# Later modulation turns and earlier weight splits around the output projection of a two-block transformer kernel

## The chip, the cores and the metric

The kernel runs on one core of one Trainium2 chip. The metric is the device time of one execution in microseconds (us). Engines are named as the profile names them: PE is TensorE (PEld its weight loads), DVE is VectorE, ACT is ScalarE, POOL is GpSimd, and SP is the engine that issues almost all DMAs (SPq in the rows).

## The reference

One token sequence of 256 positions and 1024 features goes through two layers of a first block and one layer of a second block. The change touches the layers of the first block only:

```
for l in range(2):
    mod = silu(c) @ w_mod[l] + b_mod[l]          # 6 x 1024 values
    shift1, scale1, gate1, shift2, scale2, gate2 = split(mod)
    h = rms_norm(x, norm1) * (1 + scale1) + shift1
    y_pool, y_nsa = pool_mixer(...), nsa_mixer(...)   # from h @ w_in
    mix = concat(y_pool, y_nsa) @ w_out
    x = x + gate1 * mix
    h2 = rms_norm(x, norm2) * (1 + scale2) + shift2
    x = x + gate2 * (square(relu(h2 @ w_ff1)) @ w_ff2)
```

All weights are float32. The output is compared as float32 too, so each float32 matrix product is made from three passes over a high and a low half.

## The kernel before, in words

**Weights.** The weight matrices lie in 1 MB panels (128 partitions x 2048 values). SP loads panel k of a layer into one of six raw slots (`load`, L338), ACT copies it rounded into one of four high slots (`split_hi`, L405), DVE subtracts to get the low half in place (`split_lo`, L411), and PE multiplies with both. A slot is free again when PE has finished the panel (`split_free`). In each layer of the first block panels 8 and 9 (`L_POOL`) are the part of `w_out` for the pooled features, panels 10 and 11 (`L_ATT`) the part for attention, and panels 12 and up (`L_FF`) the feed-forward weights in the order up, up, down, up, down and so on.

**Modulation.** `mod` is a product of one vector with a large matrix. It isn't made on PE: SP loads units of 1 MB of `w_mod` into two buffers (`load_mod`, L345, waits until the unit before the last has been used), DVE multiplies four slices of a unit by a column of the activated `c` and sums them (`dve_mod`, L1043), and two units make a pair. PE then sums a finished pair over the partitions (`pe_mod`, L508). A layer's units are worked off in numbered turns, `mod(0)` to `mod(11)` in `dve_layer` and `mod(0)` to `mod(5)` in `pe_layer`: PE's `mod(n)` needs the turns 2n and 2n+1 of DVE. In layer 0 all twelve turns do work. In layer 1 turns 8 to 11 and PE's `mod(4)` and `mod(5)` are empty. The other units are worked off in the feed-forward stage.

**Order.** The engines run program order, written out by hand. Near the change it is, for PE (`pe_layer`, L676 to L705): the last attention products and transposes between quarters of panels 8 and 9; then the first half of panel 10, `mod(3)`, its second half; the first half of panel 11, `mod(4)`, its second half; the sum of squares of the columns 0 to 3 of the new x (`pe_norm_sum`, L518), `mod(5)`, that of columns 4 to 7; then the feed-forward stage. For ACT (L986 to L998): the high copies of the attention output (`mixed`), `split_hi` of panels 11 to 13 among them, the squares of columns 0 to 3, `split_hi` of panel 14, the squares of columns 4 to 7, then the root and the scaling of the norm. For DVE it is the list that the diff changes, ending in the eight updates of x (L1287), the norm (L1073, L1078) and the feed-forward steps. For SP it is the list of `sp_layer`, in which `gate_mod(n)` loads the unit for turn n in layer 0 and for turn n in layer 1 where there is one; it waits for turn n-2, and what stands behind it in the list waits with it.

Of the kernel before, what the change touches and what calls it, by code (L numbers as in the profile page):

```python
# [96 lines left out]
def build(nc, a, out, layers=DEPTH):  # L97
# [8 lines left out]
    with ctx:  # L106
# [190 lines left out]
        def slot(k):  # L297
            return k % SPLIT
# [9 lines left out]
        def place(m, k):  # L308

            return divmod(4 * (m.c if isinstance(m, Turn) else m) + k, RING_W)  # L310

        def w_raw(m, k):
            return raw[:, place(m, k)[1], :]

        def w_lo(m, k):
            return ring_w[:, place(m, k)[1], :]
# [21 lines left out]
        def load(sp, m, k):  # L338

            n, at_slot = place(m, k)  # L340
            if n:
                sp.wait_ge(split_free, SPLIT + 4 * m + k - RING_W + 1)
            sp.dma_start(w_raw(m, k), a["panels"][4 * m + k]).then_inc(raw_ready[at_slot], 16)

        def load_mod(sp, l, u):  # L345

            sp.wait_ge(mod_used, MOD_PANELS * l + u + 1)
            sp.dma_start(modw[:, u % 2, :], a["modw"][MOD_PANELS * l + u]).then_inc(modraw[u % 2], 16)

        def sp_layer(sp, l, ahead):  # L350

            m = 11 * l

            def gate_mod(n):

                if n + 4 * (l > 0) < 12:
                    load_mod(sp, l, 8 + n + 4 * (l > 0))

            gate_mod(0)
            gate_mod(1)  # L360
            load(sp, m, 6)
            load(sp, m, 7)
            gate_mod(2)
            load(sp, m, 8)
            gate_mod(3)
            load(sp, m, 9)
            gate_mod(4)
            load(sp, m, 10)
            gate_mod(5)
            load(sp, m, 11)  # L370
            load(sp, m, 12)
            gate_mod(6)
            load(sp, m, 13)
            gate_mod(7)
            gate_mod(8)
            gate_mod(9)
            load(sp, m, 14)
            load(sp, m, 15)
            gate_mod(10)
            gate_mod(11)  # L380
            load(sp, m, 16)
            load(sp, m, 17)
            load_mod(sp, l, 20)
            load_mod(sp, l, 21)
            for k in (18, 19, 20, 21):
                load(sp, m, k)
            with sp.Fori(0, FF_PASSES) as i:
                for n in range(1, 4):
                    mm = Turn(i, m + n)
                    load(sp, mm, 18)  # L390
                    for mp in range(2):
                        if ahead:

                            u = MOD_PANELS * l + 20 + 2 * n + mp + 6 * i
                            sp.wait_ge(mod_used, u + 1)
                            sp.dma_start(modw[:, mp, :], a["modw"][u]).then_inc(modraw[mp], 16)
                        load(sp, mm, 19 + mp)
                    load(sp, mm, 21)
            e = m + FF_STEPS // 2 - 1
            for u in (34, 35) if ahead else (22, 23):  # L400
                load_mod(sp, l, u)
            for k in (18, 19, 20, 21):
                load(sp, e, k)
# [7 lines left out]
        def split_lo(dve, m, k):  # L411

            dve.wait_ge(hi_done, 4 * m + k + 1)
            nc.vector.tensor_tensor(w_lo(m, k), w_raw(m, k), w_hi[slot(k)][:, :].bitcast(F32),  # L414
                                    ALU.subtract).then_inc(lo_done, 1)
# [627 lines left out]
        def dve_mod(dve, pair, o, half):  # L1043

            dve.wait_ge(modraw[half], 16 * pair if not isinstance(pair, int) or pair else 16)
            unit = modw[:, half, :].rearrange("p (b k n) -> p b k n", b=2, k=4)
            for kc in range(4 * half, 4 * half + 4):
                if kc == 4:

                    dve.wait_ge(mod_used, 2 + 2 * pair + 1)  # L1050
                elif kc:
                    dve.wait_ge(mod_links, 6 * pair + kc - (kc > 4))
                src, c = unit[:, :, kc % 4, :], cact[:, kc:kc + 1]
                if kc == 0:
                    ins = nc.vector.tensor_scalar(o, src, c, None, ALU.mult)
                else:
                    ins = nc.vector.scalar_tensor_tensor(o, src, c, o, ALU.mult, ALU.add)  # L1057
                ins.then_inc(mod_used if kc % 4 == 3 else mod_links, 1)

        def dve_modc(dve, done, count, c0, bias, pair):  # L1060

            dve.wait_ge(macc_free, 2 + 2 * pair + 2)
            n = bias.shape[1]
            c1 = c0 - 48 if c0 >= 48 else c0
            nc.vector.tensor_tensor(modc[:, c1:c1 + n], bank[7][:, MOD_AT + c0:MOD_AT + c0 + n], bias, ALU.add).then_inc(done, 1)
            dve.wait_ge(done, count)
# [14 lines left out]
        def dve_layer(dve, l, link, ahead):  # L1081
            m = 11 * l
# [4 lines left out]
            def mod(turn):  # L1087

                n = turn // 2
                pair = 12 * l + n + (6 if l else 4)  # L1090
                if pair < 12 * l + 10:
                    if turn % 2 == 0:
                        dve.wait_ge(macc_free, 2 * pair + (0 if n else 2))
                    dve_mod(dve, pair, maccs[(n + 1) % 2], turn % 2)
# [48 lines left out]
            def weigh(un):  # L1143

                bp, u = un // 4, un % 4
                bi, tt = u // 2, u % 2
                o = bank[4 + u % 2][:, 0:390].rearrange("p (s d) -> p s d", s=6)
                f, t = fac[:, un % 2, :], o_kinds[un % 3]
                dve.wait_ge(pv_full, 8 * l + un + 1)
                link(nc.vector.reciprocal(f, o[:, :, 64]))  # L1150
                link(nc.vector.tensor_tensor(pairs(f), pairs(f), win(gts[:, :, :].rearrange("p t n -> p (t n)"), 0, P, [[1, 3], [12, 2]], 24 * tt + 3 * (2 * bp + bi)), ALU.mult))
                nc.vector.tensor_tensor(t, o[:, :, 0:64], f.unsqueeze(2).to_broadcast([P, 6, 64]), ALU.mult).then_inc(gfree[u % 2], 1)
                dve.wait_ge(gfree[u % 2], 9 * l + (8 + 6 * bp + u) // 2 + 2)
                if un >= 3:
                    dve.wait_ge(tr_full, 8 * l + un - 2)
                nc.vector.tensor_reduce(o_sum[un % 3], t.rearrange("p (k g) d -> p (g d) k", k=3), AX.X, ALU.add).then_inc(o_ready, 1)
# [3 lines left out]
            def mixed(b):  # L1160

                dve.wait_ge(mix_his, 4 * l + b + 1)
                nc.vector.tensor_tensor(mix_lo[:, 4 + b, :], bank[6][:, 0:T], mix_hi[:, 4 + b, :].bitcast(F32), ALU.subtract).then_inc(mix_los, 1)
# [96 lines left out]
            weigh(2)  # L1260
            weigh(3)
            mixed(0)
            mod(6)
            mixed(1)
            for g in range(4):

# [6 lines left out]
            weigh(5)  # L1273
            split_lo(dve, m, 11)
            weigh(6)
            mod(7)
            mixed(2)
            weigh(7)
            mixed(3)
            mod(8)  # L1280
            mod(9)
            for kc in range(KC):
                if kc % 4 == 0:
                    dve.wait_ge(out_rows, 2 * l + kc // 4 + 1)
                if kc % 4 == 2:
                    used(L_ATT + kc // 4)
                nc.vector.scalar_tensor_tensor(x[:, kc, :], bank[kc // 2][:, (kc % 2) * T:(kc % 2 + 1) * T], modc[:, 16 + kc:17 + kc], x[:, kc, :],  # L1287
                                               ALU.mult, ALU.add).then_inc(x_ready, 1)
                if kc == 1:
                    split_lo(dve, m, 12)  # L1290
                if kc == 3:
                    mod(10)
                    mod(11)
                    if l:
                        split_lo(dve, m, 13)
            if l == 0:
                split_lo(dve, m, 13)
            dve_modc(dve, modc_ready, 3 * l + 3, 24, lc[:, LC_BM + 8:LC_BM + 24], 12 * l + 9)
            link(nc.vector.scalar_tensor_tensor(gcol[:, KC:2 * KC], modc[:, 32:40], 1.0, lc[:, LC_N2:LC_N2 + KC], ALU.add, ALU.mult))
            dve_norm(dve, 2 * l + 1, KC, 24)  # L1300
            split_lo(dve, m, 14)
            dve_ff(dve, m, L_FF, 16 * l, l=l, mods="ahead" if ahead else "tail")

            if ahead:
# [1039 lines left out]
```

## Time and profile before

| | |
|---|---|
| runs | 1331.53, 1335.06, 1339.7 us, median 1335.06 |
| the profiled execution's own time | 1331.53 us |
| its span, first to last instruction | 1329.4 us |
| mean granted clock of PE | 0.966 of full |
| PE busy | 1241.3 us, 93% |
| DVE busy | 933.6 us, 70% |
| ACT busy | 620.7 us, 47% |
| DMA | 247.84 MB, 186 GB/s over the span |

The profile is one execution; the rows below are from it. The 2.1 us between its span and its own time lie around the first and the last instruction. In a timeline a row is one run of equal instructions: its start, how long it lasts, engine and line of the kernel, and in square brackets how long the engine had been idle and what ended that.

### The profile page before, as it was taken

What the parts mean: (1) busy time and instruction counts of PE and PEld (TensorE: products, weight loads), DVE (VectorE), ACT (ScalarE), POOL (GpSimd) and SP (SyncE); (2) the same over time, 40 slices, a digit from 0 to 9 for tenths busy, and PEclk for the clock granted to TensorE, in tenths of its full rate; (3) what the DMA queues carried; (4) which work ended last, traced back from release to release, by engine and by line L of the source; (5) the groups of instructions that cost most, each with busy time, mean ns of one, the idle gap of its engine ahead of it and who ended that gap; (6) DMA issues with size and microseconds to landing.
All of it is one profiled execution on the core that took longest, in us unless ns stands there. A gap on an engine that the chain in (4) does not pass through costs nothing.

```text
span 1329.4 us, 21440 instructions
## 1 busy us (share of the span) xinstructions
PE 1241.3 (93%) x8834; PEld 1140.5 (86%) x8834; DVE 933.6 (70%) x1223; ACT 620.7 (47%) x828; POOL 48.2 (4%) x54
## 2 busy tenths in 40 slices
PE   6699999999999999999999998998889997999997
PEld 6688879998988888999998987886779986899996
DVE  5888787768879885855557469878865554755553
ACT  2444344444443624444444443488875523544432
POOL 1004000000000320000000000000000000000000
PEclk8799999999989999999999998999989988999999
DMA  9752366667666315455555532446644442455520
GB/s 379 300 228 96 130 250 242 234 255 282 246 242 246 135 64 201 159 187 179 181 219 207 190 127 95 158 162 228 224 177 148 175 159 95 159 191 189 181 105 32
DMA packets 43631, 247.84 MB, mean 186 GB/s; under 512 B 4160, under 2 KB 12368, under 8 KB 15520
## 3 DMA queue, kind: packets, MB, share of 16 engines
q1 hardware_dynamic: 43104, 244.57, 49.8%
q0 software_dynamic: 448, 2.14, 0.4%
q8 instruction: 59, 0.97, 0.3%
q14 instruction: 20, 0.16, 0.0%
HBM read 245.58 MB, written 1.11 MB: 186 GB/s over the span
## 4 chain that ended last, share of the span: by engine, by line
PE 70%; DVE 16%; DMA 7%; ACT 4%; issue 3%; SPq 0%; POOL 0%; DVEq 0%; ACTq 0%
PE bank L419 14%; PE bank L421 14%; PE bank L420 14%; PE bank L722 11%; PE bank L723 5%; DMA arena<-in_modw 5%; DVE ring_w L414 4%; PE bank L805 2%; DVE macc L1057 2%; DVE arena L1958 1%; PE bank L846 1%; DVE arena L1057 1%; ACT w_hi L409 1%; DMA arena<-dscr 1%; PE bank L514 1%
## 5 line engine op out<-in xcount | busy, mean ns | idle before, releaser
L414 DVE TENSOR_TENSOR ring_w<-raw,w_hi 128x2048 fp32r<-128x2048 f32 x170 | 389.4, 2294 | 159.3 <-ACT w_hi L409 158.6
L409 ACT ACTIVATE w_hi<-raw 128x2048 fp32r<-128x2048 f32 x170 | 323.9, 1909 | 139.7 <-PE bank L421 123.0
L722 PE MATMUL bank<-act,w_hi 128*128 128x512 f32 x768 | 281.8, 408 | 17.1 <-DVE arena L1340 5.9
L419 PE MATMUL bank<-act,w_hi 128*128 128x256 f32 x800 | 236.4, 295 | 8.8 <-DVE act L1078 7.2
L419 PE MATMUL bank<-ff_hi,w_hi 128*128 128x256 f32 (+1 forms) x816 | 230.9, 283 | 1.0 <-issue 1.0
L421 PE MATMUL bank<-ff_hi,ring_w 128*128 128x256 f32 (+1 forms) x816 | 231.3, 283 | 0.0
L420 PE MATMUL bank<-ff_lo,w_hi 128*128 128x256 f32 (+1 forms) x816 | 231.3, 283 | 0.0
L420 PE MATMUL bank<-act,w_hi 128*128 128x256 f32 x800 | 228.8, 286 | 0.0
L421 PE MATMUL bank<-act,ring_w 128*128 128x256 f32 x800 | 228.5, 286 | 0.0
L723 PE MATMUL bank<-act,ring_w 128*128 128x256 f32 x768 | 218.1, 284 | 0.0
L722 PEld LDWEIGHTS bank<-act,w_hi 128*128 128x128 f32 x768 | 146.5, 191 | 57.1 <-issue 10.9
L419 PEld LDWEIGHTS bank<-act,w_hi 128*128 128x128 f32 x800 | 155.5, 194 | 18.4 <-issue 16.6
L419 PEld LDWEIGHTS bank<-ff_hi,w_hi 128*128 128x128 f32 x816 | 156.0, 191 | 3.1 <-issue 1.1
L420 PEld LDWEIGHTS bank<-act,w_hi 128*128 128x128 f32 x800 | 156.2, 195 | 0.1
L420 PEld LDWEIGHTS bank<-ff_lo,w_hi 128*128 128x128 f32 x816 | 156.2, 191 | 0.0
L421 PEld LDWEIGHTS bank<-ff_hi,ring_w 128*128 128x128 f32 x816 | 156.2, 191 | 0.0
L421 PEld LDWEIGHTS bank<-act,ring_w 128*128 128x128 f32 x800 | 155.8, 195 | 0.0
L723 PEld LDWEIGHTS bank<-act,ring_w 128*128 128x128 f32 x768 | 148.5, 193 | 0.0
L1012 ACT ACTIVATE arena<-bank 128x256 f32<-128x256 f32 x96 | 36.6, 382 | 153.7 <-PE bank L723 153.3
L1057 DVE SCALAR_TENSOR_TENSOR macc<-arena,cact,macc 128x512 f32<-128x512 f32 x105 | 78.8, 751 | 3.3
L419 PE MATMUL bank<-mix_hi,w_hi 128*128 128x256 f32 x256 | 75.2, 294 | 3.2 <-DVE mix_lo L2104 3.2
L420 PE MATMUL bank<-mix_lo,w_hi 128*128 128x256 f32 x256 | 73.4, 287 | 0.0
(324 smaller groups left out, 1695.2 us busy)
## 6 DMA issues: line engine op xcount, KB each, us to landing
raw<-in_panels SPq DMA_DIRECT2D x170, 1024.0 KB, 4.8
arena<-in_modw SPq DMA_DIRECT2D x48, 1024.0 KB, 6.8
mixf<-dscr SPq DMA_DIRECT2D x8, 512.0 KB, 4.3
arena<-dscr SPq DMA_DIRECT2D x8, 512.0 KB, 4.9
mixf<-dscr SPq DMA_DIRECT2D x8, 256.0 KB, 5.7
arena<-dscr SPq DMA_DIRECT2D x8, 256.0 KB, 6.1
cst<-in_cst SPq DMA_DIRECT2D x1, 1251.5 KB, 7.8
arena<-in_x SPq DMA_DIRECT2D x1, 1024.0 KB, 5.1
```

The source lines that it names most:

```text
L409: nc.scalar.activation(w_hi[slot(k)][:, :], w_raw(m, k), ACT.Copy).then_inc(hi_done, 1)
L414: nc.vector.tensor_tensor(w_lo(m, k), w_raw(m, k), w_hi[slot(k)][:, :].bitcast(F32), ALU.subtract).then_inc(lo_done, 1)
L419: nc.tensor.matmul(o, wh, xh, start=start, stop=False, skip_group_check=skip)
L420: nc.tensor.matmul(o, wh, xl, start=False, stop=False, skip_group_check=skip)
L421: return nc.tensor.matmul(o, wl, xh, start=False, stop=stop, skip_group_check=skip)
L514: last = nc.tensor.matmul(bank[7][:, bass.ds(col + 2 * n + c, 1)], src[:, n, c * P:(c + 1) * P], ones[:, 0:1], start=True, stop=True)
L722: nc.tensor.matmul(bank[4 + c][:, :], wh[:, s:s + P], act2[:, kc, :, :], start=kc == 0, stop=False)
L723: last = nc.tensor.matmul(bank[4 + c][:, 0:T], wl[:, s:s + P], act_hi[:, kc, :], start=False, stop=kc == KC - 1)
L805: mm = lambda o, w, x, first=False, last=False: nc.tensor.matmul(o, w, x, start=first, stop=last, skip_group_check=True)
L846: last = nc.tensor.matmul(o[:, s:s + 65], pt[2 * g + br][:, c], vt[:, 0, 2 * br + g, :], start=True, stop=tt == 0)
L1012: nc.scalar.activation(fr[par][:, c * T:(c + 1) * T], bank[4 + c][:, T:2 * T], ACT.Copy).then_inc(ff_cross, 1)
L1057: ins = nc.vector.scalar_tensor_tensor(o, src, c, o, ALU.mult, ALU.add)
```

## The change

On SP the loads of panels 14 and 15 now stand ahead of `gate_mod(8)`, that of panel 16 ahead of `gate_mod(10)`, and that of panel 17 ahead of `gate_mod(11)`. On DVE the turns 6 and 7 move from between the attention work to behind its end (`mixed(3)`). Each of them is followed by the low split of a feed-forward panel, 12 and 13, which stood among and behind the updates of x. The low split of panel 14 moves from behind the norm to behind the fourth update, ahead of turn 10. Turn 11 moves from between the fourth and the fifth update to behind the eighth. PE and ACT keep their instructions and their order. No instruction is added or dropped.

```diff
@@ -372,14 +372,14 @@
             gate_mod(6)
             load(sp, m, 13)
             gate_mod(7)
+            load(sp, m, 14)
+            load(sp, m, 15)
             gate_mod(8)
             gate_mod(9)
-            load(sp, m, 14)
-            load(sp, m, 15)
+            load(sp, m, 16)
             gate_mod(10)
+            load(sp, m, 17)
             gate_mod(11)
-            load(sp, m, 16)
-            load(sp, m, 17)
             load_mod(sp, l, 20)
             load_mod(sp, l, 21)
             for k in (18, 19, 20, 21):
@@ -1260,7 +1260,6 @@
             weigh(2)
             weigh(3)
             mixed(0)
-            mod(6)
             mixed(1)
             for g in range(4):
 
@@ -1273,10 +1272,13 @@
             weigh(5)
             split_lo(dve, m, 11)
             weigh(6)
-            mod(7)
             mixed(2)
             weigh(7)
             mixed(3)
+            mod(6)
+            split_lo(dve, m, 12)
+            mod(7)
+            split_lo(dve, m, 13)
             mod(8)
             mod(9)
             for kc in range(KC):
@@ -1286,19 +1288,13 @@
                     used(L_ATT + kc // 4)
                 nc.vector.scalar_tensor_tensor(x[:, kc, :], bank[kc // 2][:, (kc % 2) * T:(kc % 2 + 1) * T], modc[:, 16 + kc:17 + kc], x[:, kc, :],
                                                ALU.mult, ALU.add).then_inc(x_ready, 1)
-                if kc == 1:
-                    split_lo(dve, m, 12)
                 if kc == 3:
+                    split_lo(dve, m, 14)
                     mod(10)
-                    mod(11)
-                    if l:
-                        split_lo(dve, m, 13)
-            if l == 0:
-                split_lo(dve, m, 13)
+            mod(11)
             dve_modc(dve, modc_ready, 3 * l + 3, 24, lc[:, LC_BM + 8:LC_BM + 24], 12 * l + 9)
             link(nc.vector.scalar_tensor_tensor(gcol[:, KC:2 * KC], modc[:, 32:40], 1.0, lc[:, LC_N2:LC_N2 + KC], ALU.add, ALU.mult))
             dve_norm(dve, 2 * l + 1, KC, 24)
-            split_lo(dve, m, 14)
             dve_ff(dve, m, L_FF, 16 * l, l=l, mods="ahead" if ahead else "tail")
 
             if ahead:
```

## Rows read from the trace of the kernel before

**Rows 1.** The page: busy time, share of the span and instructions of each engine.

```profile
PE 1241.3 (93%) x8834; PEld 1140.5 (86%) x8834; DVE 933.6 (70%) x1223; ACT 620.7 (47%) x828; POOL 48.2 (4%) x54
```

**Rows 2.** Waits of 138 to 215 us: who for whom, total, times, longest (us).

```profile
PE bank L842 <- DVE mix_lo L1268: 1.0, 1, 1.0
```

**Rows 3.** Timeline of PE, layer 0: start, duration, line, operation, shapes, count.

```profile
167.70 0.95 PE L514 MATMUL bank<-cst,macc 128*128 128x1 f32 x8
...
174.34 0.95 PE L514 MATMUL bank<-cst,arena 128*128 128x1 f32 x8
178.11 1.89 PE L521 MATMUL bank<-arena,cst 128*128 128x256 f32 x8
179.84 0.95 PE L514 MATMUL bank<-cst,macc 128*128 128x1 f32 x8
180.65 1.97 PE L521 MATMUL bank<-arena,cst 128*128 128x256 f32 x8
```

**Rows 4.** Timeline of DVE, layer 0, same columns.

```profile
140.12 2.33 DVE L1057 SCALAR_TENSOR_TENSOR macc<-arena,cact,macc 128x512 f32<-128x512 f32 x3
...
155.00 3.11 DVE L1057 SCALAR_TENSOR_TENSOR macc<-arena,cact,macc 128x512 f32<-128x512 f32 x4
...
162.20 0.43 DVE L1163 TENSOR_TENSOR mix_lo<-bank,mix_hi 128x256 fp32r<-128x256 f32 x1 [0.84 <-ACT mix_hi L938]
162.54 0.48 DVE L1055 TENSOR_SCALAR arena<-arena,cact 128x512 f32<-128x512 f32 x1
163.05 5.54 DVE L1057 SCALAR_TENSOR_TENSOR arena<-arena,cact 128x512 f32<-128x512 f32 x7
168.51 0.87 DVE L1287 SCALAR_TENSOR_TENSOR x<-bank,modc,x 128x256 f32<-128x256 f32 x2
169.30 2.28 DVE L414 TENSOR_TENSOR ring_w<-raw,w_hi 128x2048 fp32r<-128x2048 f32 x1
...
178.43 1.65 DVE L1287 SCALAR_TENSOR_TENSOR x<-bank,modc,x 128x256 f32<-128x256 f32 x4
...
183.69 0.88 DVE L1073 SCALAR_TENSOR_TENSOR arena<-x,gcol,rs 128x256 f32<-128x256 f32 x2 [1.12 <-ACT rs L866]
```

**Rows 5.** Timeline of ACT, layer 0: two squares, then a high split.

```profile
172.18 0.81 ACT L871 ACTIVATE arena<-x 128x256 f32<-128x256 f32 x2 [2.35 <-DVE x L1287]
172.90 1.90 ACT L409 ACTIVATE w_hi<-raw 128x2048 fp32r<-128x2048 f32 x1
```

**Rows 6.** Timeline of SP's DMA issues, layer 0 (start and issue time).

```profile
165.01 0.33 SPq L343 DMA_DIRECT2D raw<-in_panels  x1
...
178.30 0.33 SPq L343 DMA_DIRECT2D raw<-in_panels  x1
```

**Rows 7.** DMA issues of 160 to 166 us: count, KB each, us to landing.

```profile
raw<-in_panels SPq DMA_DIRECT2D x1, 1024.0 KB, 4.7
arena<-in_modw SPq DMA_DIRECT2D x1, 1024.0 KB, 6.8
```

**Rows 8.** Stretches: us; busy PE, PEld, DVE, ACT, POOL; PE clock, DMA share, GB/s.

```profile
61.00:62.60 1.60, 0.00 (x0) 0.00 (x0) 1.60 (x2) 0.00 (x0) 0.00 (x0) 1.00 0.81 159
...
63.00:66.00 3.00, 3.00 (x15) 3.00 (x16) 2.89 (x7) 0.47 (x1) 0.00 (x0) 0.50 1.01 426
...
144.00:149.00 5.00, 4.64 (x36) 4.26 (x36) 2.69 (x7) 2.06 (x2) 0.00 (x0) 1.00 0.46 187
...
528.00:534.00 6.00, 6.00 (x19) 4.18 (x18) 5.82 (x13) 2.91 (x7) 0.00 (x0) 0.53 0.54 223
```

**Rows 9.** Timeline of PE ahead of layer 0, at a granted clock of 0.50.

```profile
39.56 1.87 PE L514 MATMUL bank<-cst,arena 128*128 128x1 f32 x8 [4.51 <-DVE arena L1057]
```

**Rows 10.** Timeline of PE, layer 1: the same places as rows 3.

```profile
511.48 0.95 PE L514 MATMUL bank<-cst,macc 128*128 128x1 f32 x8
521.00 3.62 PE L521 MATMUL bank<-arena,cst 128*128 128x256 f32 x16
```

## The prediction

> **What bounds the kernel now.** I read the page first: PE is busy for 93% of the span [rows 1], so time is lost wherever PE stands still, and won only where it stands still today. Next the waits in the stretch that the diff touches, the end of attention and the output projection. In layer 0, from the last attention products at 138 us to the end of the sums of squares at 182.6 us, PE waits once, for 1.0 us, at 143.4 us for the low halves of L1268 [rows 2]. Layer 1 runs the same program 343.8 us later (511.48 against 167.70) [rows 3, 10]. Then the timelines of PE and DVE side by side. PE reads a finished pair of modulation turns in the middle of panel 10 at 167.7 us [rows 3]; the turns that it needs there, 6 and 7, were finished on DVE at 142.4 and 158.1 us [rows 4], so it doesn't wait. `mod(4)` stands at 174.3 us and needs the turns 8 and 9, finished at 168.6 us [rows 3, 4]. From there PE has no gap up to 182.6 us. Two half panels take (174.3 - 167.7 - 0.8) = 5.8 us, so a half is 2.9 us; a `mod` takes 0.8 us before the next begins [rows 3]. What the reader is to see: in this stretch PE is the bound, and DVE has work that PE will read, done some 10 us ahead.
>
> **What is removed.** Turns 6 (2.9 us) and 7 (3.1 us) leave the attention part. Nobody is helped. The one wait of PE there is for L1268, behind copies of ACT that wait for PE's own matmuls; the last `mixed` of DVE at 162.20 us waits for ACT, which waits for PE's transposes [rows 4]. At most the 1.0 us per layer [rows 2] could come back, 0 at the least. I take 0.
>
> **What DVE does after `mixed(3)`, layer 0.** It begins at 162.6 us in both kernels, since that end hangs on ACT and PE. Durations from rows 4: turn 6 2.9 us, turn 7 3.1 us, a pair of turns 6.0 us (0.5 + 5.5), a low split 2.3 us.
> Turn 6 ends at 165.5, split 12 at 167.8, turn 7 at 170.9, split 13 at 173.2, turns 8 and 9 at 179.2 us.
> Their data: the unit of turn 8 can now be asked for only when turn 6 is done and panel 15 has been issued (165.01 us [rows 6]), so at 165.5 us. A unit issued right behind a panel lands after 6.8 us, one alone after about 4.7 [rows 7]. So turn 8's unit is there at 172.3 us and turn 9's (asked for at 170.9) at 175.6 us, both before they are wanted (173.2 and 176.1 us). That cover is thin, 0.9 and 0.5 us.
> The high copies of panels 12 and 13 come from ACT in time, as it keeps its order.
>
> **What PE waits for, layer 0.** First stall: the first half of panel 10 ends at 167.7, but turn 7 ends at 170.9: 3.2 us. Then `mod(3)` to 171.7 and two halves to 177.5 us. Second stall: `mod(4)` needs turn 9, at 179.2: 1.7 us. Then to 180.0, and the last half to 182.9 us (now 178.1 [rows 3]).
> Behind this waits everything that PE's in-order list holds, and SP: the load of panel 17 needs panel 11 finished (now issued at 178.30 us, at PE's end of panel 11 [rows 6]), and the unit of turn 11 now stands behind it.
>
> **The updates and the norm, layer 0.** Updates 0 to 3 take 1.7 us, to 180.9 us. The low split of panel 14 then waits for the last square (0.4 us) and the high copy behind it on ACT (1.9 us) [rows 5], to 183.2 us, and ends at 185.5. This wait is new: turn 10 and the updates 4 to 7 stand behind it. Turn 10 to 188.4, updates to 190.0 us. Turn 11's unit: 182.9 + 0.4 for the issue + 6.8 = 190.1 us. Turn 11 ends at 193.2 us. Only then can PE run `mod(5)`, and only behind that the second sum of squares. From `mod(5)` to the first instruction of the norm it is 183.7 - 179.8 = 3.9 us now [rows 3, 4]: the norm begins at 197.1 us instead of 183.7: 13.4 us late.
>
> **The clock, layer 0.** Before `mod(5)` PE will have stood still for about 8.5 us (184.7 to 193.2). In the trace such pauses end in a granted clock of 0.50, 1.2 GHz: `mod`'s eight products take 1.87 us instead of 0.95 after a pause of 4.5 us [rows 3, 9], and the four sums of squares, 1.97 us now [rows 3], would take up to twice as long, 1.8 us more. That is 0.9 + 1.8 = 2.7 us more, together 16.1 us. After an early stall (61.0 to 62.6 us holds no matmul) the clock was 0.50 over at least 3 us of work [rows 8]; at half rate that loses 1.6 us. After the first stall I expect the same; in layer 0 the second stall of 1.7 us takes that up, because DVE sets its end.
>
> **Layer 1.** Turns 8 to 11 are empty there. The first stall is the same, 3.2 us (511.5 to 514.7), the second doesn't exist, so the clock's 1.6 us is paid too: every later end of PE moves by 4.8 us. Panel 10 ends at 515.2 + 4.8 = 520.0 and panel 11 at 521.0 + 4.8 = 525.8 us [rows 10]. DVE: split 13 ends at 517.0 (173.2 + 343.8), updates 0 and 1 at 517.9, updates 2 and 3, which want panel 10 finished, at 520.9, then square, high copy and low split of panel 14 at 525.5, the last updates, which want panel 11, at 527.2 and their squares at 527.6 us. PE's eight sums take 3.6 us [rows 10] and end at 529.4 us, still set by PE, since only the last sums want what is ready at 527.6. That is 4.8 us late. With a full clock it is the bare 3.2 us. The new wait for panel 14's split is hidden here under PE's last half panel; without that cover it would cost up to 4.6 us. I take 4.8 us.
>
> **After the norm.** Panel 14's low split no longer stands behind the norm, 2.3 us of DVE. PE doesn't wait for DVE in the first feed-forward steps, so this is worth 0. The feed-forward stage itself keeps its length, and PE is its bound: the shifts of both layers go through to the end. The moved loads gain nothing: panel 14 is asked for when panel 8 is finished, in both orders.
>
> **Sum.** 16.1 + 4.8 = 20.9 us on the profiled execution's own 1331.5 us: 1352.4 us. The median of the runs shown is 3.5 us above that execution, so a median of the changed kernel can lie up to 3.5 us higher; I take some 1 us of it: **1353.5 us**.
>
> **Of the clock, by rule and by row.** The rows show a drop after a pause of some 2 us at 61 us, and none after the 1.0 us at 143.4 us (granted 1.00 from 144 us on [rows 2, 8]). The Trainium skill (TensorE: Matmul & The Clock Gate, Why this matters for your kernels) warns against idle stretches between bursts of matmuls, but of longer ones than my two stalls. By that rule only the long pause ahead of `mod(5)` costs clock. By the rows layer 1 pays 1.6 us more; by the rule it doesn't, and the sum would be 19.3 us instead of 20.9.
>
> **Rivals.**
> (a) Stalls without a drop of the clock. For it: the 1.0 us wait of rows 2 left the clock at 1.00. Against: the drop at 63 us [rows 8]. If the long pause costs nothing either, 13.4 + 3.2 = 16.6 us: 1348 us.
> (b) The transfers come late. The cover of turns 8 and 9 is under 1 us. If units land 2 us later than in rows 7, turns 8, 9 and 11 each slip (about +1, +1 and +2 us), and a long drop of the clock (0.53 over 6 us [rows 8], which loses 3 us of work) adds 1.5 in each layer: 1352.4 + 4 + 3 = 1359 us.
> (c) Not slower: PE doesn't come to stand at `mod(3)`. Place: DVE after `mixed(3)`. It decides if turn 7 is done by 167.7 us, 3.2 us earlier than I work out; that takes a start at 159.4 us. Freed of 6 us of turns, DVE would have to pull the last `weigh` and `mixed` forward. Against: their waits end on ACT and PE [rows 4]. It would bring back at most the 1.0 us of each layer and give 1329.5 us to 1331.5 us.
> (d) Only layer 0's first stall and layer 1's matter, as turns 10 and 11 hide beside PE: 3.2 + 1.7 + 3.2 = 8 us, 1340 us. Against: PE needs only 1.7 us for its first sums while DVE has 12 us of work left.
>
> **Numbers.** Forecast 0.50, (a) 0.20, (b) 0.17, (c) 0.05, (d) 0.08. The forecast's own range is 1349 to 1358 us. The range for 8 in 10 is 1345 to 1361: it takes in (a), and most of (b) with the median's 3.5 us. A change of 1% is 13.4 us, about what a measurement of this kernel can tell from none; the border to slower is 1345 to 1348 us. Slower by over 1%: forecast, (b) and most of (a): 0.85. Within 1%: (d), most of (c) and a rest of (a): 0.13. Faster 0.02.
>
> **What would show it.** In the changed kernel's waits PE should have two new ones at L514 for DVE in layer 0, about 3 and 1.7 us (or less, if the clock fell), a third of some 8 us, and one of 3 us in layer 1. The norm's first L1073 should start near 200 us instead of 183.7, and in layer 1 about 5 us later than that shift alone gives. DVE's split of panel 14 should show an idle time of about 2.3 us for ACT. If PE has no wait at L514, (c) holds. If DVE's turns wait for DMA, (b). If the granted clock stays at 1.00 after the stalls, (a).

## The result, and the profile after

The changed kernel takes 1355.43 us (median of 4 runs, 1354.82 to 1356.13) against 1334.46 us for the kernel before (4 runs, 1331.53 to 1339.7): the ratio is 1.0154, with a 95% interval of 1.0138 to 1.0170. It is slower by 21.0 us. The forecast was 1353.5 us, a range of 1345 to 1361, and 0.85 for slower by over 1%. Its sum was 20.9 us.

The page of the changed kernel, busy time of each engine (compare [rows 1]):

```profile
span 1356.8 us, 21440 instructions
PE 1254.7 (92%) x8834; PEld 1149.8 (85%) x8834; DVE 933.9 (69%) x1223; ACT 621.2 (46%) x828; POOL 48.3 (4%) x54
```

Nothing was added: every engine has as many instructions as before. PE's busy time grows by 13.4 us all the same, as more of its work ran at half clock (mean granted clock 0.957 against 0.966). This profiled execution took 1358.94 us, 3.5 us more than the median, and the profiled one of before 1331.53, 2.9 us less than its median, so the two spans differ by 27.4 us and not by 21; where the extra time lies is told below.

All waits of PE from 140 to 280 us (compare [rows 2]):

```profile
PE bank L514 <- DVE macc L1057: 11.5, 2, 8.7
PE bank L722 <- DVE arena L1336: 3.6, 2, 2.4
PE bank L722 <- DVE act L1078: 2.8, 1, 2.8
PE bank L842 <- DVE mix_lo L1267: 1.0, 1, 1.0
```

The first row is new: L514 is `pe_mod`, and it waits for L1057, the turns. The last row is the old wait of 1.0 us, which the freed DVE did not shorten. The timeline of PE in layer 0 (compare [rows 3]):

```profile
169.44 1.05 PE L514 MATMUL bank<-cst,macc 128*128 128x1 f32 x8 [2.81 <-DVE macc L1057]
177.66 1.01 PE L514 MATMUL bank<-cst,arena 128*128 128x1 f32 x8
181.49 1.89 PE L521 MATMUL bank<-arena,cst 128*128 128x256 f32 x8
192.11 1.87 PE L514 MATMUL bank<-cst,macc 128*128 128x1 f32 x8 [8.74 <-DVE macc L1057]
193.84 3.76 PE L521 MATMUL bank<-arena,cst 128*128 128x256 f32 x8
```

`mod(3)` waits 2.8 us, `mod(4)` doesn't wait, `mod(5)` waits 8.7 us, and it and the four sums behind it take twice as long as in rows 3. The timeline of DVE (compare [rows 4]):

```profile
160.98 0.42 DVE L1163 TENSOR_TENSOR mix_lo<-bank,mix_hi 128x256 fp32r<-128x256 f32 x1 [0.84 <-ACT mix_hi L938]
161.32 0.48 DVE L1055 TENSOR_SCALAR macc<-arena,cact 128x512 f32<-128x512 f32 x1
...
166.28 3.10 DVE L1057 SCALAR_TENSOR_TENSOR macc<-arena,cact,macc 128x512 f32<-128x512 f32 x4
...
172.01 5.55 DVE L1057 SCALAR_TENSOR_TENSOR arena<-arena,cact 128x512 f32<-128x512 f32 x7
177.48 1.65 DVE L1289 SCALAR_TENSOR_TENSOR x<-bank,modc,x 128x256 f32<-128x256 f32 x4
181.42 2.29 DVE L414 TENSOR_TENSOR ring_w<-raw,w_hi 128x2048 fp32r<-128x2048 f32 x1 [2.29 <-ACT w_hi L409]
...
186.39 1.65 DVE L1289 SCALAR_TENSOR_TENSOR x<-bank,modc,x 128x256 f32<-128x256 f32 x4
188.94 3.12 DVE L1057 SCALAR_TENSOR_TENSOR macc<-arena,cact,macc 128x512 f32<-128x512 f32 x4 [0.90 <-DMA arena<-in_modw]
...
198.68 0.88 DVE L1073 SCALAR_TENSOR_TENSOR arena<-x,gcol,rs 128x256 f32<-128x256 f32 x2 [4.28 <-ACT rs L866]
```

In both traces `mixed(3)` (L1163) hangs on ACT with the same 0.84 us of idle time: the stage starts alike, here 1.22 us earlier on the trace's own time (160.98 against 162.20). From it to the first row of the norm (L1073) it is 37.70 us, against 183.69 - 162.20 = 21.49 before. The stage has lost 16.2 us. The chain of waits shows what this hangs on, in order of time:

```profile
181.68 0.33 SPq L343
182.05 6.87 DMA arena<-in_modw
188.94 0.76 DVE macc L1057
...
192.11 1.87 PE bank L514 x8
193.98 3.64 PE bank L521 x8
197.64 0.48 ACT rs L865
```

It reads: PE ends panel 11, SP may issue panel 17, then the unit of turn 11, which lands 6.87 us later; DVE works it off; PE sums it up; only then the sums of squares, the root, the norm.

Layer 1, timeline of DVE:

```profile
526.33 0.42 DVE L1163 TENSOR_TENSOR mix_lo<-bank,mix_hi 128x256 fp32r<-128x256 f32 x1 [0.84 <-ACT mix_hi L938]
...
543.51 2.29 DVE L414 TENSOR_TENSOR ring_w<-raw,w_hi 128x2048 fp32r<-128x2048 f32 x1 [2.29 <-ACT w_hi L409]
...
550.59 0.88 DVE L1073 SCALAR_TENSOR_TENSOR arena<-x,gcol,rs 128x256 f32<-128x256 f32 x2 [2.94 <-ACT rs L866]
```

The same measure gives 24.26 us here and, in the trace of before (505.99 and 525.68), 19.69: 4.6 us lost.

### The profile page after: what moved, and what is told of

It reads as the page before. It is cut to its first block, busy times and chain, and to the rows that moved or that the text cites. A ratio compares the mean times of both kernels' runs of the same rounds, so it can differ in the third digit from the quotient of the medians.

```text
span 1356.8 us, 21440 instructions
## 1 busy us (share of the span) xinstructions
PE 1254.7 (92%) x8834; PEld 1149.8 (85%) x8834; DVE 933.9 (69%) x1223; ACT 621.2 (46%) x828; POOL 48.3 (4%) x54
## 4 chain that ended last, share of the span: by engine, by line
PE 69%; DVE 17%; DMA 7%; issue 3%; ACT 3%; SPq 0%; POOL 0%; DVEq 0%; ACTq 0%
PE bank L419 14%; PE bank L420 13%; PE bank L421 13%; PE bank L722 11%; DMA arena<-in_modw 6%; PE bank L723 5%; DVE ring_w L414 4%; DVE macc L1057 3%; PE bank L805 2%; DVE arena L1954 1%; PE bank L846 1%; DVE arena L1057 1%; DMA arena<-dscr 1%; PE bank L514 1%; PE bank L521 1%
## 5 line engine op out<-in xcount | busy, mean ns | idle before, releaser
L414 DVE TENSOR_TENSOR ring_w<-raw,w_hi 128x2048 fp32r<-128x2048 f32 x170 | 389.4, 2293 | 164.2 <-ACT w_hi L409 163.6
L722 PEld LDWEIGHTS bank<-act,w_hi 128*128 128x128 f32 x768 | 147.9, 193 | 58.9 <-issue 11.6
L419 PEld LDWEIGHTS bank<-act,w_hi 128*128 128x128 f32 x800 | 157.9, 197 | 18.7 <-issue 17.0
L420 PEld LDWEIGHTS bank<-act,w_hi 128*128 128x128 f32 x800 | 158.5, 198 | 0.1
L421 PEld LDWEIGHTS bank<-act,ring_w 128*128 128x128 f32 x800 | 157.9, 197 | 0.0
L723 PEld LDWEIGHTS bank<-act,ring_w 128*128 128x128 f32 x768 | 149.5, 195 | 0.0
L1057 DVE SCALAR_TENSOR_TENSOR macc<-arena,cact,macc 128x512 f32<-128x512 f32 x105 | 78.8, 751 | 4.1 <-DMA arena<-in_modw 0.9
L1336 DVE TENSOR_TENSOR arena<-bank,arena 128x256 f32<-128x256 f32 x96 | 38.6, 419 | 52.4 <-ACT arena L1012 52.4
```

The costliest lines, as they stand in the source:

```text
L419: nc.tensor.matmul(o, wh, xh, start=start, stop=False, skip_group_check=skip)
L420: nc.tensor.matmul(o, wh, xl, start=False, stop=False, skip_group_check=skip)
L421: return nc.tensor.matmul(o, wl, xh, start=False, stop=stop, skip_group_check=skip)
L722: nc.tensor.matmul(bank[4 + c][:, :], wh[:, s:s + P], act2[:, kc, :, :], start=kc == 0, stop=False)
L723: last = nc.tensor.matmul(bank[4 + c][:, 0:T], wl[:, s:s + P], act_hi[:, kc, :], start=False, stop=kc == KC - 1)
L1336: nc.vector.tensor_tensor(fr[par][:, c * T:(c + 1) * T], bank[4 + c][:, 0:T], fr[par][:, c * T:(c + 1) * T], ALU.add).then_inc(ff_sum, 1)
```

## The experiments

The measure used below is that of the last section: from the start of `mixed(3)` to the first instruction of the norm, minus 21.49 us in layer 0 and 19.69 us in layer 1. It is free of what happens elsewhere in an execution, which moves the whole by some us. Each ratio is against runs of the kernel before on the same chip. The stages are read from one profiled execution of each kernel, so their sum and the median's distance needn't agree: by its ratio `mod3_later` lies 18 us above the kernel before (20.4 in the stages), `loads_only` 16 (18.8) and `turns67_back` 9 (11.7), but `fill_pauses` 19 (16.7). The intervals reach some 2 to 4 us to each side. A gain in a stage is therefore shown for the stage, and for the whole kernel only where the ratios differ clearly.

| kernel | layer 0, us | layer 1, us | median, us | ratio, 95% interval |
|---|---|---|---|---|
| changed kernel | 16.2 | 4.6 | 1355.4 | 1.0154 (1.0138 to 1.0170) |
| the same, second trace | 16.4 | 4.6 | 1361.4, 2 runs | 1.0190 (1.0159 to 1.0222) |
| `mod3_later` | 19.4 | 1.0 | 1354.7 | 1.0133 (1.0105 to 1.0162) |
| `fill_pauses` | 13.6 | 3.1 | 1356.0 | 1.0141 (1.0119 to 1.0163) |
| `sp_as_before` | 15.2 | 5.8 | 1356.7 | 1.0153 (1.0135 to 1.0171) |
| `split14_back` | 16.3 | 4.6 | 1355.5 | 1.0140 (1.0122 to 1.0158) |
| `split14_sp_back` | 13.4 | 4.6 | 1352.6 | 1.0129 (1.0106 to 1.0152) |
| `turns67_back` | 11.7 | 0.0 | 1345.0 | 1.0070 (1.0050 to 1.0090) |
| `turns67_split14_back` | 6.0 | 0.0 | 1340.4 | 1.0027 (1.0015 to 1.0040) |
| `turns67_only` | 8.7 | 1.1 | 1347.5 | 1.0072 (1.0053 to 1.0092) |
| `loads_only` | 18.8 | 0.0 | 1351.5 | 1.0119 (1.0101 to 1.0138) |
| `before_filled` | -0.7 | 0.0 | 1334.2 | 0.9990 (0.9978 to 1.0002) |

### PE's stall at mod(3)

`mod3_later`, from the changed kernel:

```diff
             pe_out(pe, m, L_ATT, (0, 8)).then_inc(out_rows, 1)
-            mod(3)
             pe_used(pe, pe_out(pe, m, L_ATT, (8, 16)))
             pe_out(pe, m, L_ATT + 1, (0, 8)).then_inc(out_rows, 1)
+            mod(3)
             mod(4)
```

> The changed kernel, but PE's mod(3) moves from the middle of panel 10 to the middle of panel 11, just ahead of mod(4). Theory (PE's stall on turn 7, and the clock that falls behind it, are what layer 1 pays): layer 1 has no wait at mod(3) any more. Its DVE chain with the split of panel 14 still ends about 1.3 us later than in the kernel before, so layer 1 pays 1.3 us instead of some 4.5. Layer 0 stays as it is, as mod(4) waits for turn 9 in both. Some 3.3 us less than the changed kernel: about 1352 us. Rival (the stall is hidden and the cost of layer 1 is DVE's new order): no difference, 1355 us.

Layer 1 went from 4.6 to 1.0 us; 1.3 was expected, and the rival said 4.6. So PE's stall, with the clock behind it, is what layer 1 pays in the changed kernel. Without it 1.0 us stays: the chain with panel 14's split ends later, and PE's last sums wait 0.76 us for ACT's squares. The whole hardly moved, as layer 0 got worse, which the theory had not foreseen. PE, and then turn 11 on DVE, in layer 0 of this kernel:

```profile
174.84 0.95 PE L514 MATMUL bank<-cst,macc 128*128 128x1 f32 x8
180.24 1.86 PE L514 MATMUL bank<-cst,arena 128*128 128x1 f32 x8 [4.45 <-DVE arena L1057]
```

```profile
194.70 3.11 DVE L1057 SCALAR_TENSOR_TENSOR macc<-arena,cact,macc 128x512 f32<-128x512 f32 x4 [4.05 <-DMA arena<-in_modw]
```

In the changed kernel PE stood still for 2.8 us at `mod(3)` and not at `mod(4)`; here it stands still once, for 4.45 us at `mod(4)`, and behind that `mod(4)` and the last half of panel 11 ran at half clock. Panel 11's end frees SP's load of panel 17, and the unit of turn 11 stands behind that; it is issued at 187.83 us in this trace and turn 11 waits 4.05 us for it. That is the 3.1 us more. A stall costs here through the clock, and then through the queue of SP.

### What the clock costs

`fill_pauses`, from the changed kernel; nobody reads what `fill` writes:

```diff
+            def fill(n):
+                for _ in range(n):
+                    nc.tensor.matmul(bank[5][:, 0:T], ident, cst[:, C_COS:C_COS + T], start=True, stop=True)
...
+            fill(6)
             mod(3)
...
             pe_norm_sum(pe, 2 * l + 1, (0, 1, 2, 3))
+            if l == 0:
+                fill(18)
             mod(5)
```

> The changed kernel with matmuls of constants added that nobody reads (128x256 float32, about 0.43 us each): 6 ahead of mod(3) in both layers, 18 ahead of mod(5) in layer 0, where PE stands still for 2.8 and 8.7 us. The waits end when they did. Theory (the fall of the granted clock costs time on the path): the clock stays at 1.00 through these places, mod(5) and the four sums of squares behind it take 0.95 + 1.9 us instead of 1.87 + 3.8 (2.7 us won), and layer 1 wins the 1.6 us behind its stall; layer 0's first stall wins nothing, as the second takes it up. About 4.3 us less: 1351 us. Rival (the fall of the clock is hidden): 1355 us, or slightly more for the added work.

PE of this kernel, layer 0, and the stretch that holds `mod(5)` and the sums:

```profile
170.11 1.05 PE L514 MATMUL bank<-cst,macc 128*128 128x1 f32 x8 [0.21 <-DVE macc L1065]
178.28 1.05 PE L514 MATMUL bank<-cst,arena 128*128 128x1 f32 x8 [1.26 <-DVE arena L1065]
...
192.83 1.05 PE L514 MATMUL bank<-cst,macc 128*128 128x1 f32 x8 [1.01 <-DVE macc L1065]
193.74 1.97 PE L521 MATMUL bank<-arena,cst 128*128 128x256 f32 x8
```

```profile
193.00:199.00 6.00, 3.23 (x18) 2.45 (x18) 2.38 (x7) 2.03 (x5) 0.00 (x0) 0.99 0.49 175
```

With PE kept busy the sums take 1.97 us instead of 3.76 and the `mod` 1.05 instead of 1.87. Layer 0 wins 2.6 us (2.7 expected) and layer 1 1.5 (1.6 expected). The wait of `mod(4)`, 1.26 us, is back now that the clock no longer delays PE: in the changed kernel the slow clock had hidden it. The rival, that the clock's fall is hidden in these places, falls by the stages. For the whole kernel the gain isn't shown: the two ratios differ by 1.7 us, and their intervals allow both none and the 4.1 us. In this trace the time lies elsewhere: from layer 1's norm to the end it takes 810.0 us, against 806.2 in the changed kernel's, for no reason that the runs show.

### SP's list and the split of panel 14

`sp_as_before` puts the four loads back in their old places and keeps DVE's new order; `split14_back` only puts one split back behind the norm; `split14_sp_back` does both.

```diff
                 if kc == 3:
-                    split_lo(dve, m, 14)
                     mod(10)
...
             dve_norm(dve, 2 * l + 1, KC, 24)
+            split_lo(dve, m, 14)
```

> The changed kernel with SP's list as it was before the change; DVE's order stays the changed one. Theory (the time is in the turns of DVE, the moved loads only decide when turn 11's unit comes): panel 14 is asked for 13 us later, at the end of turn 7, and still lands ahead of its high copy; the unit of turn 11 no longer stands behind panel 17 and lands before it is wanted, so DVE's 0.9 us of waiting for DMA goes. 0 to 1 us less than the changed kernel: 1354.5 to 1355 us. Rival (the moved loads are needed with this order of DVE): panels 14 to 16 come late and it is 3 us or more slower than the changed kernel.

> The changed kernel, with the low split of panel 14 back behind the norm. It takes 2.3 us of waiting for ACT and 2.3 us of work out of DVE's chain ahead of turn 10. Theory (turn 11 waits for its unit, which SP asks for behind panel 17, that is behind PE's end of panel 11): turn 11 now waits some 4 us for DMA instead of 0.9, ends where it did, and layer 0 keeps its 17 us; layer 1 is bound by PE and keeps its 4.4. 1355 us. Rival (the split of panel 14 is what makes turn 11 late): 4.5 us less, 1351 us.

> The changed kernel, with both the low split of panel 14 behind the norm and SP's list as before, so that turn 11's unit is asked for at the end of turn 9. Theory: either part alone gains next to nothing, since the other sets the same end; both together free turn 11: its unit lands some 7 us after turn 9's end (179.2 on the timeline of before), the turn ends at 189 instead of 193 us, and layer 0 loses about 13 us instead of 17. 1351 us. Rival (the two are independent): same as the kernel with only the split moved back.

Either alone gains little: 1.0 us and nothing. In `split14_back` DVE's chain is 4.6 us shorter, and DVE waits for its data instead, at turn 10 and at turn 11 (some 4 us were expected at turn 11 alone; timeline of DVE):

```profile
184.79 0.49 DVE L1055 TENSOR_SCALAR macc<-arena,cact 128x512 f32<-128x512 f32 x1 [3.21 <-DMA arena<-in_modw]
...
191.44 3.11 DVE L1057 SCALAR_TENSOR_TENSOR macc<-arena,cact,macc 128x512 f32<-128x512 f32 x4 [2.24 <-DMA arena<-in_modw]
```

Both together gain 2.9 us in layer 0 (4 expected: turn 10 still waits 2.7 us for its unit). The two are not independent, which was the rival: each hides behind the other. In `sp_as_before` layer 1 lost 5.8 us instead of 4.6, though the edit doesn't touch the order of work there. PE's stall is the same, 2.81 us (528.9 to 531.7 us), but the clock fell inside it, some 2.0 us after PE had come to stand, and stayed at half up to 537.8 us. In the changed kernel it was still 1.00 through the stall and `mod(3)` (534.8 to 535.8 us), and at half only from 536.0 to 539.4 us. Two rows of stretches of `sp_as_before`:

```profile
530.00:531.00 1.00, 0.00 (x0) 0.00 (x0) 0.93 (x3) 0.00 (x0) 0.00 (x0) 0.96 0.22 90
531.00:532.00 1.00, 0.26 (x2) 0.26 (x2) 1.00 (x2) 0.00 (x0) 0.00 (x0) 0.50 0.00 0
```

From `mod(3)` to the sums PE took 12.3 us (531.74 to 544.05) instead of 11.1 (534.79 to 545.90), which is the 1.2 us. The same stall can cost one or the other. The shorter time was seen in four traces (those with 4.6 us in layer 1), the longer in this one only, and what decides it wasn't tested.

### Which part costs what

`turns67_back` is the changed kernel with turns 6 and 7 and SP's list as before. `turns67_split14_back` also has the split of panel 14 as before. `turns67_only` is the kernel before with just the two turns moved:

```diff
             mixed(0)
-            mod(6)
             mixed(1)
...
             weigh(6)
-            mod(7)
             mixed(2)
             weigh(7)
             mixed(3)
+            mod(6)
+            mod(7)
             mod(8)
```

> The changed kernel with turns 6 and 7 back in the attention part and SP's list as before; the splits of panels 12 and 13 behind mixed(3), the split of panel 14 ahead of turn 10, and turn 11 behind the updates stay. Theory: no wait at mod(3). In layer 0 the turns 8 and 9 end at about 175.3 us of the timeline of before, so mod(4) waits 1 us, the chain updates, square, copy and split of panel 14, turn 10, updates, turn 11 ends at 189 us, mod(5) begins 9.3 us later than before, and the clock adds 2.7 us: 12 us. Layer 1: under 0.5 us. 12.5 us above the kernel before: 1347 us. Rival (all of the cost hangs on turns 6 and 7): within 2 us of the kernel before. Rival (the moved split and turn 11 make all of layer 0's delay): 1350 us or more.

> The changed kernel with turns 6 and 7, SP's list and the low split of panel 14 as before. What stays of the change: the splits of panels 12 and 13 ahead of turn 8, and turn 11 behind the last updates. With turns 6 and 7 back alone layer 0 lost 12 us and layer 1 nothing. Theory: 4.6 us of that are the wait for ACT's copy and the split of panel 14. Turn 11 ends at 185 to 187 us on the timeline of before, mod(5) begins 5 to 7 us late and the clock adds up to 2 us: layer 0 loses 7 us, layer 1 nothing, 1342 us. Rival (the splits of panels 12 and 13 make turns 8 and 9 late, and that is all): 12 us stay, 1346 us. Rival (the split of panel 14 is all of it): 1335 us.

> The kernel before, with only turns 6 and 7 moved behind mixed(3), directly ahead of turn 8; splits, turn 11 and SP's list as before. Times on the timeline of before. Turn 7 ends at 168.5, so mod(3) waits 0.8 us instead of 2.8. SP asks for the units of turns 8 and 9 at 165.4 and 168.5 and for panels 14 and 15 right behind, so four transfers of 1 MB queue up: turn 8 waits for its unit to some 170 us, turn 9 to 173, turn 10 (asked behind the panels) to 180.6, turn 11 to 183.5 and ends at 186.6. mod(5) begins some 6.6 us later than before, the clock adds up to 2 us. Theory (a chain of turn, transfer, turn that the move starts late): layer 0 loses 7 to 9 us, layer 1 about 1 us, 1343 us. Rival (only the order of the splits and of turn 11 costs): within 2 us of before. Rival (turns 6 and 7 make the whole loss): 1350 us or more.

With turns 6 and 7 (and SP's list) back, layer 1 is exactly as before, although its splits stay moved: all of layer 1's loss goes with these two turns. Layer 0 keeps 11.7 us (12 expected); with SP's list alone back it had kept 15.2. Of these 5.8 us go with the split of panel 14 (4.6 expected, plus part of the clock), and 6.0 us stay with the splits of panels 12 and 13 ahead of turn 8 and turn 11 behind the updates (7 expected). The two turns alone cost 8.7 us in layer 0 (7 to 9 expected) and 1.1 us in layer 1. The parts don't add up: 8.7 and 11.7 alone, 16.2 together. They lie on one chain, and each delay partly waits for the other's.

`loads_only` is the kernel before with SP's new list:

> The kernel before with only SP's list changed (panels 14 to 17 ahead of the units of turns 8, 10 and 11). DVE asks for turn 8's unit at 162.5 us of the timeline of before, but SP can now only issue it behind panel 15, which waits for PE's end of panel 9 at 165.0. Theory (the moved loads are no free move: they suit only an order in which turns 6 and 7 come late): turn 8's unit lands at 172 us, turn 9's at 174.5, turn 9 ends at 178, mod(4) waits 3.5 us, and turn 11's unit stands behind panel 17 and lands at 189 us; turn 11 ends at 192 instead of 178.5. Layer 0 loses 12 to 15 us, layer 1 nothing: 1348 us. Rival (loads moved earlier can't cost anything): 1335 us, no difference.

Its DVE waits for two units (timeline of DVE), and PE for DVE (timeline of PE):

```profile
171.64 0.49 DVE L1055 TENSOR_SCALAR arena<-arena,cact 128x512 f32<-128x512 f32 x1 [9.76 <-DMA arena<-in_modw]
192.01 3.11 DVE L1057 SCALAR_TENSOR_TENSOR macc<-arena,cact,macc 128x512 f32<-128x512 f32 x4 [7.77 <-DMA arena<-in_modw]
```

```profile
177.76 1.50 PE L514 MATMUL bank<-cst,arena 128*128 128x1 f32 x8 [4.02 <-DVE arena L1057]
195.17 1.87 PE L514 MATMUL bank<-cst,macc 128*128 128x1 f32 x8 [8.58 <-DVE macc L1057]
```

Four loads moved up the list, and layer 0 loses 18.8 us, more than in the whole change: a load that moves up a queue holds back what it passes, and its own semaphore wait goes with it. The expectation named the mechanism but said 12 to 15 us. It left out that the stall of 4.0 us also lets the clock fall, so that panel 11 ends later and with it the unit of turn 11, as in `mod3_later`.

### What lies outside the stage

> The changed kernel once more, for a second trace of it. The first one had two losses that lie outside the diff's stretch: 3 us in layer 0's feed-forward stage, where a unit of w_mod landed in 8.4 us instead of 6.8 and PE waited 2.4 us for DVE, and about 3 us in the second block. Theory (they are scatter of transfers and of the moment at which the clock falls): in this trace layer 0's output stage loses 17 us and layer 1's 4 to 5 us again, and the losses outside differ by a us or more from the first trace. Rival (they belong to the change): the same losses at the same places.

The stages repeat within 0.2 us (16.4 and 4.6). Outside, the first trace had PE wait 2.4 us in layer 0's feed-forward stage at 247.8 us, where before it waited 0.9. The second trace's waits of PE, 140 to 280 us:

```profile
PE bank L514 <- DVE macc L1057: 11.7, 2, 8.9
PE bank L722 <- DVE arena L1336: 4.9, 2, 2.6
```

So this loss is there again, and larger (4.9 us in two waits, against 3.6), which speaks against mere scatter, the theory here. What DVE waits for there is a unit of `w_mod` that landed after 8.4 and 8.2 us in the two traces and 6.8 in the trace of before, though each was issued right behind a panel. In `turns67_only` DVE waits as long at this place (8.3 us), in `sp_as_before` and `split14_back` it doesn't (6.5 and 6.6 us). Whether the order of the list or the moment decides it stays open. The median, 21.0 us, leaves no room for it on top of 16.2 + 4.6 us in most executions. Behind layer 1's norm the two traces take 806.2 and 808.5 us, the kernel before 803.7, and the kernels of the experiments 804.1 to 810.0, so this second loss follows no single edit made here. The trace of before is that of its fastest execution.

### A version of the kernel before with the pauses filled

> The kernel before with matmuls of constants that nobody reads in three places where PE stands still in it: 5 behind the sums of squares of each layer's second norm, 9 behind the layer norm ahead of the second block's feed-forward; and with mod(5) behind the second four sums of squares instead of ahead of them. Theory (in these places part of the loss is the half clock behind the pause): 0.4 us in each layer, 0.5 us for mod(5), 2.3 us behind the layer norm, where eight pairs of matmuls run at half clock: some 3.5 us less than the kernel before, 0.25%. Rival (the work behind the pause is paced by the norm's columns and not by the clock): no difference.

The ratio is 0.9990 (0.9978 to 1.0002): no difference that can be told. In layer 0 the stage up to the norm's first instruction won 0.7 us by `mod(5)` behind the sums; in layer 1 nothing changed up to there. The added matmuls stand behind that point. There layer 0 won nothing, although the clock stayed at 1.00 to 192 us: from the norm's first instruction to the start of the third low split (L414) it is 18.30 us, 18.29 before. Layer 1 won the 0.4 us that were expected: 18.23 us instead of 18.68. Behind the layer norm the clock was at 0.50 from 1122 to 1130 us in the kernel before. Here it was 1.00 up to 1130 us and fell only then, behind another wait of 1.46 us, yet nothing was won:

```profile
1122.00:1126.00 4.00, 3.58 (x17) 2.67 (x15) 3.82 (x6) 1.51 (x4) 0.00 (x0) 1.00 0.00 0
1130.00:1134.00 4.00, 3.82 (x12) 2.65 (x13) 3.82 (x6) 3.48 (x5) 0.00 (x0) 0.60 0.00 0
```

```profile
1131.97 4.49 DVE L414 TENSOR_TENSOR ring_w<-raw,w_hi 128x2048 fp32r<-128x2048 f32 x2
1136.83 0.76 DVE L1346 TENSOR_TENSOR arena<-bank,arena 128x256 f32<-128x256 f32 x2 [0.37 <-ACT arena L1018]
```

PE's next wait is for L1346, and DVE gets to that only behind two low splits (4.49 us together) that follow the norm, at whatever clock PE runs: from the norm's first row (L2115, here L2123) to the end of this wait it is 13.59 us in both traces. The rival held in this place and in layer 0: the work behind these pauses isn't set by the clock. In layer 1 the theory held, for 0.45 us. No kernel here beats the one before.

## Why the prediction was right

**The bound and the place.** PE has no slack in this stage and DVE some 10 us: it held. Nothing came back for the freed DVE: the wait of 1.0 us at L842 is unchanged, and rival (c) fell. Behind the 2.8 us at `mod(3)` the granted clock was 0.50, as the row of the changed kernel below shows, and in `sp_as_before` it fell some 2.0 us into the same stall. The Trainium skill (TensorE: Matmul & The Clock Gate, Why this matters for your kernels) warns of longer pauses than these, so the row was the better guide. The prediction called both its stalls shorter than the page's; the first, at 3.2 us as forecast, was about as long, so that the rule spoke less clearly against a loss in layer 1 than it made out.

```profile
171.00:172.00 1.00, 1.00 (x6) 1.00 (x6) 0.98 (x2) 0.00 (x0) 0.00 (x0) 0.50 0.80 319
```

**Layer 0.** Predicted 16.1 us, measured 16.2. By step, predicted and measured: first stall 3.2 and 2.8 us (neighbouring rows of DVE overlap by 0.1 us, which I added up as if they didn't); second stall 1.7 or less and 0; wait for ACT ahead of panel 14's split 2.3 and 2.29; wait of turn 11 for its unit 0.1 and 0.90; pause ahead of `mod(5)` 8.5 and 8.74; `mod(5)` and sums slower by 2.7 and 2.7. That turns 8 and 9 wouldn't wait, by a cover of under 1 us, held too. `fill_pauses` shows that the 2.7 us are the clock, and `split14_back` with `split14_sp_back` that the end of turn 11 hangs on panel 11 through SP, as worked out.

**Layer 1.** Predicted 4.8 us, measured 4.6, of which 1.5 went with the clock kept up and all with turns 6 and 7 back. Rival (a), stalls without a fall of the clock, fell, and so did the sum without layer 1's 1.6 us. Rival (d) fell with layer 0: turns 10 and 11 are not hidden beside PE.

**What was missed.** Two terms were put at nothing that are not. "The feed-forward stage itself keeps its length": in the changed kernel the clock fell once more when that stage began, and its first up panel ran at half clock until 208 us, which cost 1.2 us more; and PE waited 2.4 us instead of 0.9 for a late unit, 3.0 us with the clock behind it, in both traces of this kernel, but with no room in the median. "The moved loads gain nothing" is true, but they do not cost nothing: with the turns in their old place they cost 18.8 us (`loads_only`), and in the changed kernel 1.0 us. Rival (b), late transfers, was right only for the feed-forward stage. Turn 11's 0.9 us are not a late transfer: its unit took 6.87 us (6.8 forecast) and landed 27.9 us after the start of `mixed(3)`, as forecast, but DVE was through with the updates 0.7 us sooner than forecast. That the whole came out at 21.0 us by median, so close to the sum of 20.9, is partly luck: executions of one kernel here differ by 3 us and more.

## What to carry to other kernels

When one engine moves work out of its own busy stretch, look up in the other engines' lists where the result is read: here PE read it in the middle of a panel. 6 us of DVE work moved off a stretch with 10 us of slack cost 9.8 us in the two stages by itself (`turns67_only`), and 20.8 us with the splits, turn 11 and the loads moved as well. Follow the delay through the issuing queue as well: a load waits with all that stands ahead of it, so late work leads to a late panel, to a late request, to a late transfer. Cost the clock behind each new pause by the rows of the same trace, but only where PE, and not another engine's chain, sets the next step.

## What the runs showed of the hardware that was not expected

A fall of the granted clock can hide a wait: in the changed kernel PE had no wait at `mod(4)` because it came there later by the half clock; with the clock kept at 1.00 the wait was there, 1.26 us, and layer 0's stage still won 2.6 us. Matmuls that nobody reads keep the clock up (0.99 over 193 to 199 us), but in the kernel before they won 0.45 us in layer 1 and nothing in layer 0 and behind the layer norm. The same stall of 2.81 us was followed by 3.4 us at half clock in one trace, and in another the clock fell 2.0 us into the stall and stayed at half for 6.8 us. And two transfers of 1 MB issued one behind the other landed after 4.8 and 6.8 us in one place and after 4.8 and 8.4 in another; what makes the difference is open.
